# Spatial gating in a decoder trunk: mixing issued between the u tiles, layer-norm weight and bias moved behind it

### What is the reference?

```python
def sgu_mixer(h, w_in, ln_g, ln_b, w_s, b_s, w_out):
    u, v = jnp.split(jax.nn.gelu(h @ w_in, approximate=False), 2, axis=-1)   # each 3072 wide
    v = layer_norm(v, ln_g, ln_b)
    s = chunk_spatial_mix(v.reshape(bsz, L, A_GROUPS, A_GROUP_DIM), w_s, b_s).reshape(bsz, L, A_HALF)
    return (u * s) @ w_out, v        # the samples' v rows are an output of the kernel

def chunk_spatial_mix(v, w_s, b_s):  # in blocks of 128 positions, 8 groups of 384 features
    w = jnp.where(causal[None], w_s, 0.0)
    s = jnp.einsum('gij,bnjgd->bnigd', w, vp) + b_s.T[None, None, :, :, None]
```

### What does the change do?

In layers 0 and 3 the 48 tiles, the mix and the splitting are now one list written out by hand for each engine, and no loop.

- **Mix between tiles.** Behind u tile 4 to 8 (tiles 28 to 32 of 48) PE mixes two chunks each, behind the later ones one each (`MIX_AFTER`), into the two `TURN` banks. DVE reads a chunk at the start of its next step (`unmix`), multiplies by u in place in `feat` (`gate`), and makes `actl` in groups of four (`low`); ACT makes `acth` in groups of four at the end of a step (`high`).
- **Weight and bias of the layer norm behind the mix.** The weight is per feature, so it commutes with the mixing of positions: `s = g * (W v^) + (b * rowsum(W) + b_s)`. The rows come as 96 x 128 by two small DMAs of SP at the very start and are transposed once to columns (`lncols`). PE makes the row sums of W by a matmul with ones behind tile 12, DVE makes the 24 shift rows `ln_shift` in tiles 15 to 22. The `unmix` applies both. The two broadcast copies of 128 x 3072 are gone, and DVE's L970 with them.
- **Samples feature-major.** The samples' gelu goes to `vs` [128, 8, 24] and is never transposed. Mean and variance over the features are two matmuls with ones (behind tiles 24 and 26), the rest is small DVE operations on 192 elements. Their mix is a multiplication and an addition. For the output they are transposed by two PE transposes behind tile 31 and stored by two DMAs. POOL's three instructions are gone; POOL keeps the mask of the mixing weights.
- The mixing weights are transposed behind tile 8 and not after tile 47.

The order on PE at the end of layer 0's input projection, before: the last matmuls of tile 47 (`xh`, `xl` by `whi`, `wlo`), the end of the loop, then the mixing matrices `ws_nat` and the chunks.

The diff, cut to what the text speaks of:

```diff
-            add(("mix", layer), tile=HC, act=HC)
+            add(("mix", layer), act=HC)
...
+            for src, row in (("ln_a_g", 0), ("ln_a_b", 2 * HC)):
+                sp.dma_start(ln_rows[row:row + 2 * HC, :],
+                             A[src].rearrange("a (c p) -> (a c) p", p=P)).then_inc(ln_rows_landed, 16)
...
+        MIX_AFTER = {HC + u: [2 * u - 8, 2 * u - 7] if u < 9 else [u + 1] for u in range(4, HC - 1)}
+        MIX = TURN
...
-            pool.dma_start(ln_gain[:, :], A["ln_a_g"][s:s + 1, :].broadcast_to([P, HALF]))\
-                .then_inc(ln_landed, 16)
...
-            b_s = A["b_s_a"][s:s + 1]
-            for b in range(NBLK):
-                pool.dma_start(ws_bias[:, :, b * P:(b + 1) * P], b_s.broadcast_to([P, GROUPS, P]))\
-                    .then_inc(ws_bias_landed, 16)
...
+            pool.dma_start(ws_bias[:, :, :], A["b_s_a"][s:s + 1].broadcast_to([P, GROUPS, P]))\
+                .then_inc(ws_bias_landed, 16)
...
-            v, n = vts[:, :], 3 * s
-            pool.tensor_scalar(v, v, moments[0:NSAMP, NBLK, 0:1], lninv[0:NSAMP, NBLK:NBLK + 1],
-                               ALU.subtract, ALU.mult).then_inc(samples_normed, 1)
-            pool.wait_ge(samples_normed, n + 1)
-            pool.tensor_tensor(v, v, ln_gain[0:NSAMP, :], ALU.mult).then_inc(samples_normed, 1)
-            pool.wait_ge(samples_normed, n + 2)
-            pool.tensor_tensor(v, v, ln_bias[0:NSAMP, :], ALU.add).then_inc(samples_normed, 1)
...
+            def turn(m):
+                pe.wait_ge(func_done, at["func"] + m + 1)
+                need(pe, unturned, 2 * (at["turn"] + m - 1))
+                out = TURN[m % 2]
+                for b in range(NBLK):
+                    mm = pe.transpose(out[:, b * P:(b + 1) * P], gbuf[:, m % BANKS, b * P:(b + 1) * P],
+                                      ident[:, :])
+                mm.then_inc(turned, 1)
+            def mix(c):
+                g = c // GC
+                pe.wait_ge(ln_scaled, 2 * LN_STEPS * s + 2 * (c * P // LN_COLS) + 2)
+                need(pe, mix_read, HC * s + c - 1)
+                for b in range(NBLK):
+                    mm = pe.matmul(MIX[c % 2][:, b * P:(b + 1) * P], vt[:, b, c * P:(c + 1) * P],
+                                   ws_t[:, g, :], start=True, stop=True, skip_group_check=True)
+                mm.then_inc(mix_made, 1)
+            for i in range(2 * HC):
+                slot, half, j = i // 2 % SLOTS, i % 2, i % BANKS
+                pe.wait_ge(w_lo, 2 * at["piece"] + i + 1)
+                need(pe, bank_read, at["tile"] + i - BANKS + 1)
+                if i == 0:
+                    for c in range(DC):
+                        pe.wait_ge(xl_done, DC * new_norm + c + 1)
+                        mm = tile_mms(pe, ps[j], slot, half, [c], xh, xl, 0, DC)
+                elif i == HC:
+                    tile_mms(pe, ps[j], slot, half, range(4), xh, xl, 0, DC)
+                    turn(HC - 1)
+                    mm = tile_mms(pe, ps[j], slot, half, range(4, DC), xh, xl, 0, DC)
+                else:
+                    mm = tile_mms(pe, ps[j], slot, half, range(KC), xh, xl, 0, DC)
+                mm.then_inc(mm_done, 1)
...
+                if i == HC:
+                    pe.wait_ge(row_sum_done, 2 * (s + 1))
+                    pe.wait_ge(vs_done, HC * (s + 1))
+                    sgu_t.did(pe.matmul(ps[7][:, 0:NSAMP * HC], ones[:, 0:P], vs_all, start=True,
+                                        stop=True, skip_group_check=True), ("sum", s))
+                if i == HC + 2:
+                    sgu_v.wait(pe, ("sq", s))
+                    sgu_t.did(pe.matmul(ps[7][:, NSAMP * HC:2 * NSAMP * HC], ones[:, 0:P],
+                                        vs_sq[:, :, :].rearrange("p b c -> p (b c)"), start=True,
+                                        stop=True, skip_group_check=True), ("var", s))
+                if i == HC + 7:
+                    sgu_v.wait(pe, ("out", s))
+                    out = vs_out[:, :, :].rearrange("p b c -> p (b c)")
+                    for n, (lo, hi) in enumerate(VS_ROWS):
+                        mm = pe.transpose(ps[7][0:hi - lo, n * P:(n + 1) * P], out[:, lo:hi],
+                                          ident[:, :])
+                    sgu_t.did(mm, ("row", s))
+                for c in MIX_AFTER.get(i, ()):
+                    mix(c)
...
+            def unmix(c):
+                dve.wait_ge(mix_made, HC * s + c + 1)
+                dve.wait_ge(shift_done, HC * s + c + 1)
+                dve.scalar_tensor_tensor(
+                    out=prompt_cols(vt, c), in0=MIX[c % 2][:, 0:SEQ].rearrange("p (b t) -> p b t", b=NBLK),
+                    scalar=lncols[:, gain0 + c:gain0 + c + 1],
+                    in1=ln_shift[:, c:c + 1, :].broadcast_to([P, NBLK, P]), op0=ALU.mult,
+                    op1=ALU.add).then_inc(mix_read, 1)
+            def gate(c):
+                dve.wait_ge(func_done, at["func"] + HC + c + 1)
+                dve.wait_ge(mix_read, HC * s + c + 1)
+                u = feat[:, c, 0:SEQ].rearrange("p (b t) -> p b t", b=NBLK)
+                dve.tensor_tensor(u, u, prompt_cols(vt, c), ALU.mult).then_inc(gated, 1)
+                if c % 4 == 3 and c < 4 * VS_GROUPS or c >= 4 * VS_GROUPS:
+                    lo = c - 3 if c < 4 * VS_GROUPS else c
+                    if lo == 0:
+                        wv(dve, ("mix", s))
+                    us = feat[:, lo:c + 1, SEQ:TOK]
+                    dve.tensor_tensor(us, us, vs_mix[:, :, lo:c + 1].rearrange("p b c -> p c b"),
+                                      ALU.mult).then_inc(vs_gated, 1)
+            def low(c):
+                dve.wait_ge(ah_done, acts["act"] + c + 1)
+                dve.tensor_tensor(actl[:, c, :], feat[:, c, :], acth[:, c, :].bitcast(F32),
+                                  ALU.subtract).then_inc(al_done, 1)
...
+                ready = gates
+                while lows < gates and vs_gate(lows) <= vs_gate(gates - 1) and \
+                        (gates >= 4 * VS_GROUPS or lows < gates // 4 * 4):
+                    low(lows)
+                    lows += 1
+                for c in MIX_AFTER.get(i - 1, ()):
+                    unmix(c)
+                    unmixed += 1
+                while gates < min(unmixed, i - HC - 1):
+                    gate(gates)
+                    gates += 1
+                dve.wait_ge(mm_done, 2 * at["piece"] + i + 1)
+                need(dve, func_done, at["func"] + i - BANKS + 1)
+                if BANKS <= i < HC + BANKS:
+                    dve.wait_ge(vs_done, HC * s + i - BANKS + 1)
+                dve.tensor_tensor(tbuf[:, j, :], ps[j][:, 0:TOK], rinv[:, :], ALU.mult)\
+                    .then_inc(bank_read, 1)
+                split_lo(dve, 2 * (p + SLOTS) + half + 1, i // 2 % SLOTS, half, KC)
+                if i % 4 == 1 and 4 < i < HC:
+                    stats_of(i // 4 - 1)
...
+                for c in shift_chunks(i):
+                    dve.scalar_tensor_tensor(out=ln_shift[:, c, :], in0=row_sum[:, c // GC, :],
+                                             scalar=lncols[:, bias0 + c:bias0 + c + 1],
+                                             in1=ws_bias[:, c // GC, :], op0=ALU.mult, op1=ALU.add)\
+                        .then_inc(shift_done, 1)
+                for n in SAMPLE_AT.get(i, ()):
+                    sample_step(n)
+            while gates < HC:
+                gate(gates)
+                gates += 1
+            while lows < HC:
+                low(lows)
+                lows += 1
+        SAMPLE_AT = {HC + 1: (0, 1), HC + 3: (2,), HC + 4: (3,), HC + 5: (4,)}
...
+            def high(c):
+                act.wait_ge(gated, HC * s + c + 1)
+                act.wait_ge(vs_gated, VS_GATES * s + vs_gate(c))
+                if c == 0:
+                    act.wait_ge(shift_done, HC * (s + 1))
+                act.activation(acth[:, c, :], feat[:, c, :], ACT.Copy).then_inc(ah_done, 1)
...
+                if i == HC + 4:
+                    sgu_v.wait(act, ("var", s))
+                    sgu_s.did(act.activation(vs_std[:, :], vs_var[:, :], ACT.Sqrt, scale=1.0 / HALF,
+                                             bias=eps[:, :]), ("std", s))
+                split_hi(act, 16 * (p // 2 + 2), 2 * p + half + 1, i // 2 % SLOTS, half, KC)
+                act.wait_ge(bank_read, at["tile"] + i + 1)
+                if i < HC:
+                    need(act, turned, at["turn"] + i - BANKS + 1)
+                    act.activation(vs[:, :, i], tbuf[:, j, SEQ:TOK], ACT.Gelu).then_inc(vs_done, 1)
+                    act.activation(gbuf[:, j, 0:SEQ], tbuf[:, j, 0:SEQ], ACT.Gelu)\
+                        .then_inc(func_done, 1)
+                else:
+                    act.activation(feat[:, i - HC, :], tbuf[:, j, :], ACT.Gelu).then_inc(func_done, 1)
...
+                if HC + 2 <= i < HC + 2 + 2 * LN_STEPS:
+                    k = i - HC - 2
+                    if k == 0:
```

(13 more changed lines are left out.)

398 lines of the change are left out of this document (216 added, 182 removed).

### What did one profiled run look like?

How to read it: one execution, slowest core, us unless ns; L and a number is a source line. 1 busy time by engine, 2 the same in 40 slices (tenths; PEclk the granted TensorE clock), 3 DMA queues, 4 the chain that set the end, 5 groups by cost and what they waited for, 6 DMA issues and landing times.

```text
span 1790.9 us, 34799 instructions
## 1 busy us (share of the span) xinstructions
PE 1639.2 (92%) x12582; PEld 1559.9 (87%) x12582; DVE 1184.6 (66%) x1649; ACT 816.0 (46%) x1305; POOL 257.0 (14%) x216
## 2 busy tenths in 40 slices
PE   7988999999988879999996798999989899999996
PEld 6988899999977678999885358999989789999995
DVE  5677867666666777665679637666646875676653
ACT  5556435444445534443443324444446552454432
POOL 1050021001211320001245112001201400200000
PEclk9999999999999989999998799999989896999998
DMA  7435255555545725555677344555654351555551
GB/s 266 161 107 166 94 179 175 187 174 171 183 127 184 247 67 165 180 175 171 228 240 255 119 150 156 187 180 173 206 188 157 105 179 36 172 184 184 187 171 66
DMA packets 265841, 300.21 MB, mean 168 GB/s; under 512 B 6216, under 2 KB 256286, under 8 KB 265230
## 3 DMA queue, kind: packets, MB, share of 16 engines
q1 hardware_dynamic: 260124, 277.99, 47.3%
q0 software_dynamic: 5056, 21.00, 3.4%
q10 hardware_dynamic: 578, 0.08, 0.0%
HBM read 290.80 MB, written 8.25 MB: 167 GB/s over the span
## 4 chain that ended last, share of the span: by engine, by line
PE 69%; DVE 12%; issue 8%; DMA 5%; ACT 4%; DVEq 1%; POOL 1%; ACTq 0%; SPq 0%; POOLq 0%
PE banks L448 20%; PE banks L450 20%; PE banks L452 20%; DVE wlo L422 3%; PE banks L1002 2%; ACT whi L414 2%; DMA raw<-in_w_in_a 2%; PE banks L1709 1%; DMA raw<-in_w_down 1%; PE banks L1004 1%; DVE xg L560 1%; PE banks L476 1%; DVE vt L970 1%; DVE xl L566 1%; DVE sc L1677 1%
## 5 line engine op out<-in xcount | busy, mean ns | idle before, releaser
L422 DVE TENSOR_TENSOR wlo<-raw,whi 128x1024 fp32r<-128x1024 f32 (+1 forms) x480 | 632.7, 1323 | 335.7 <-ACT whi L414 334.7
L448 PE MATMUL banks<-xh,whi 128*128 128x264 f32 x2560 | 746.6, 292 | 37.8 <-DVE wlo L422 19.8
L414 ACT ACTIVATE whi<-raw 128x1024 fp32r<-128x1024 f32 (+1 forms) x480 | 497.3, 1043 | 588.8 <-PE banks L452 472.0
L450 PE MATMUL banks<-xl,whi 128*128 128x264 f32 x2560 | 733.1, 286 | 0.0
L452 PE MATMUL banks<-xh,wlo 128*128 128x264 f32 x2560 | 732.6, 286 | 0.0
L448 PEld LDWEIGHTS banks<-xh,whi 128*128 128x128 f32 x2560 | 490.3, 192 | 47.9 <-issue 23.1
L450 PEld LDWEIGHTS banks<-xl,whi 128*128 128x128 f32 x2560 | 490.7, 192 | 0.4
L452 PEld LDWEIGHTS banks<-xh,wlo 128*128 128x128 f32 x2560 | 487.9, 191 | 0.0
L448 PE MATMUL banks<-acth,whi 128*128 128x264 f32 x1216 | 349.9, 288 | 11.3 <-DVE actl L1391 10.2
L452 PE MATMUL banks<-acth,wlo 128*128 128x264 f32 x1216 | 347.7, 286 | 0.0
L450 PE MATMUL banks<-actl,whi 128*128 128x264 f32 x1216 | 347.7, 286 | 0.0
(11 more groups left out here) (249 smaller groups left out, 1396.0 us busy)
## 6 DMA issues: line engine op xcount, KB each, us to landing
raw<-in_w_up SPq DMA_DIRECT2D x88, 1024.0 KB, 4.9
raw<-in_w_in_a SPq DMA_DIRECT2D x48, 1024.0 KB, 5.0
raw<-in_w_down SPq DMA_DIRECT2D x32, 1024.0 KB, 5.1
raw<-in_w_out_a SPq DMA_DIRECT2D x24, 1024.0 KB, 5.0
raw<-in_w_down SPq DMA_DIRECT2D x16, 768.0 KB, 4.3
raw<-in_w_in_b SPq DMA_DIRECT2D x12, 1024.0 KB, 5.1
raw<-in_w_in_c SPq DMA_DIRECT2D x12, 1024.0 KB, 5.1
pages<-in_cache_k SPq DMA_DIRECT2D x16, 512.0 KB, 6.5
```

What stands on the lines that cost most here:

```text
L414: act.activation(whi[:, slot, 0:k, side], raw[:, slot, 0:k, side], ACT.Copy)\
L422: dve.tensor_tensor(wlo[:, slot, 0:k, side], raw[:, slot, 0:k, side], whi[:, slot, 0:k, side].bitcast(F32), ALU.subtract)\
L448: pe.matmul(bank[:, 0:TOK], whi[:, slot, c, side], rh[:, c0 + c, :], start=(c0 + c == 0), stop=False)
L450: pe.matmul(bank[:, 0:TOK], whi[:, slot, c, side], rl[:, c0 + c, :], start=False, stop=False)
```

### How fast was the old version?

| what | value |
|---|---|
| median of 3 runs | 1808.76 us |
| the three runs | 1808.76, 1809.82, 1794.01 us |
| span of the profiled execution | 1790.9 us |
| PE, DVE, ACT, POOL busy | 1639.2, 1184.6, 816.0, 257.0 us |
| mean granted PE clock of the span | 0.952 |

### What did the forecast say?

PE's tiles were taken to bound the kernel. Terms -23.5 - 41.2 - 11.1 + 2 x 0.3 + 0.8 = -74.4 us gave span 1716.5, plus 17.9 a median of 1734.4 us (1726 to 1742; wider range 1712 to 1762).

### What happened to the run time?

Change in run time: -4.9%.

The changed kernel takes **1711.34 us** (median of 4 runs, 1709.14 to 1713.31) against 1801.38 us of the kernel before on the same chip (4 runs, 1793.34 to 1809.82). The ratio is 0.951, with a 95% interval of 0.946 to 0.956. Of the four runs of the kernel before two lie near 1809 us and two near 1794, and beside either pair alone the changed kernel is at 0.946 or 0.954. The profiled execution has a span of 1708.9 us (forecast 1716.5) and took 1711.01 us itself.

The account below looks back on a forecast made before the run.

Parts of the forecast that it names:

- three places where PE did not run tiles at full clock: Around layers 0 and 3: the mix stage, the u half beside POOL's operations, and layer 3's hole behind tile 2.
- v half: Tiles before the u half: one transpose fewer saves 2.3 us, added transposes and matmuls cost more, net +0.3 us a layer.
- u half and mix: Tile 23's end to the output projection: 89.0 us after; gains 23.5 us in layer 0, 41.2 in layer 3 with clock.
- 24 x 0.64 = 15.4 us: PE's mixing of 24 chunks in the u half, four instructions at 0.64 us a chunk, the two narrow ones dropped.
- mixing instructions 0.16 us apart: Sign in the u half that would show the forecast: PE's mixing instructions at 0.16 us apart.
- The stalls: PE's waits in the u half: about 1 us for `vs_sq`, 0.7 and 0.8 for chunks; 2.6 us taken, bounds 0 and 12.
- Layer 3's hole: PE's gap between tiles 2 and 4 of layer 3, laid to POOL's copies: 11.1 us, all gained (bounds 6 and 11).
- SP's two issues: Two more small copies issued by SP ahead of the first weight piece: +0.8 us on the chain.
- the 17.9 us by which the median lay above the span: Offset from span to median of the runs shown (1808.8 us), added to span 1716.5 us to give 1734.4.
- the first rival: Both mix stages were slow in the median run, so the change removes layer 0's low clock too: 1719.6 us, chance 0.2.
- The handovers: Rival: mix chunks wait for DVE reads behind `wlo`; 15 tiles a layer lose 0.5 us: 1749 us, chance 0.22.
- The clock did not fall in the u half: Denies the rival that PE's clock falls there, 3.5 us a tile, up to 1902 us; chance 0.02.

Follow-up runs that it names:

- by the order: Changed kernel with all 24 chunks mixed behind tile 47 and none between the u tiles: 1747.23 us, 0.970 of the kernel before.

### Why was the prediction right, and where it was off?

**What bounds the kernel: right.** All three places where PE did not run tiles at full clock are gone from the windows, and each was tied to its cause by a run: the mix stage (33.2 us by the order, 1742.1 - 1708.9), POOL's operations (2 x 15.4 = 30.8), the copies (about 10 to 11). These were measured from different starting points and need not add up exactly; they give 75 of the 82.0 us. The stages of the run with the chunks behind tile 47, read against the kernel before, show where the rest lies. Its span is 48.8 us shorter: 30.4 in the two u halves, 10.6 in layer 3's v half, and 7.2 behind tile 47, where layer 3 takes 12.0 less (its mix stage at clock 0.72 and not 0.56) and layer 0 takes 4.7 more (0.68 and not 1.00). So the rest lies behind tile 47, where the stages' clocks differ; it was not isolated further.

**v half: right.** 68.5 us from tile 2 to 23; forecast 67.9 + 0.3. The three `ln_shift` of a tile take 0.87 us and not up to 1.2.

**u half and mix: right in kind, one term mis-sized.** Forecast 89.0 us, measured 85.6 and 85.2. The step that failed is "24 x 0.64 = 15.4 us": I took the price of a chunk from a chain in which its instructions alternated with narrow ones. In the stream a chunk costs 3.38 - 2.90 = 0.48 us, so 24 cost about 11.5 us, 4 less a layer; mixing instructions 0.16 us apart, one of the signs named, did not come. The stalls came to 1.1 + 2.2 + 0.2 = 3.5 us for the forecast 2.6; the first was called to 0.1 us, the chunks' 2.2 stood for 1.5.

**Layer 3's hole: right; SP's two issues: not shown.** 11.1 us forecast; 17.60 - 6.24 = 11.4 seen in the trace, and 9.9 when the copies came back. The start is 0.8 us later in this pair (forecast 0.8), but it varies by as much between profiles: the first `rinv` comes at 29.6 to 30.5 us with and without these two issues (once, with POOL's load put back, at 32.0).

**The sum against the span: 7.6 us short.** -82.0 for -74.4: 3.7 us in layer 0 and 2.8 in layer 3, both mostly the chunk's price, and 1.2 in parts that the change leaves alone.

**From the span to the median: wrong, and the larger error.** The prediction carried the 17.9 us by which the median lay above the span over to the changed kernel. But an execution takes only some 2 us more than its own span: 1711.01 against 1708.9, and runs of the kernel before at 1790.2 us have a span of 1788.5. So the two runs near 1809 us that were shown were not the profiled kind with an overhead; they were executions of another length. (The third, 1794.0, with 3.1 us above the span, was near the profiled kind, and the prediction names it.) Over all comparisons the kernel before showed three levels, near 1772, 1790 and 1809 us, with mean clocks of 0.962, 0.951 and 0.938. The profile of before is of the middle one, with the low clock in layer 3's mix stage alone. That the level of 1809 has it in both is what the first rival says, with a chance of 0.2; it gave 1719.6 us. It is argued from the levels, 18 to 19 us apart, which is about what a slow mix stage costs in the profiles (117.8 against 100.1 us, 118.2 against 100.6; the rival had put 15.4 on it). It is argued, too, from a profile of the kernel without POOL's operations, where both mix stages were at a low clock and whose 1780.3 us are 1809 less the two times 15.4 (1778); its other run, 1764.9, is 5 us above what the same sum gives for one slow stage. No execution of the kernel before at 1809 us was profiled. The changed kernel has only one level (mean clock 0.966 to 0.969 in 16 runs), so its median is the profiled span and 2.4 us: 15.5 us lower than carried over. With the 7.6 us of the span this is the whole distance from 1734.4 to 1711.3.

**How much of it was luck.** The forecast's own band, 1726 to 1742 with a chance of 0.48, missed. What came is the first rival less the 7.6 us of the span, 1719.6 - 7.6 = 1712.0. The mechanisms in the span were called; that the median came out beside the lower end of the range is owed to a rival that got 0.2, in the same direction as the chunk's price.

**The rivals.** The handovers do hold PE back, but for 2.2 us a layer at two tiles and not at fifteen. With the copies gone the weight pieces landed in time (5.1 us). The clock did not fall in the u half of the changed kernel, with or without doubled chunks. The Trainium skill ("TensorE: Matmul & The Clock Gate", A second HAM failure mode) tells of a kernel whose short idles between groups of matmuls made the clock oscillate; that is not borne out here: 1.00 from 105 to 215 us with 3.5 us of waits.

**What is left open.** Why the clock falls in the mix stage of some executions. It was 1.00 and 0.56 in layers 0 and 3 of one profile with the same code, 0.60 and 1.00 in another, and 1.00 in both layers of the one without the samples' matmul, where DVE paces PE. In the u halves shown it was down around PE's waits beside POOL's operations. Putting the mix between tiles took away the stage, not the reason.

### What carries over to other kernels?

A stage in which the matrix engine is paced by another engine can cost more than its idle time: here its clock fell there in some executions and stayed low behind it (0.56, then 0.65), 18 us each time. The same work put between the tiles of a long stream cost its columns only (0.105 us per 128-column fp32 instruction here), where each handover's read was not queued behind a group of other work on the reading engine. Look at what a "slack" engine does to its neighbour: 25 us of POOL work on 8 partitions, on nobody's data path, cost 15 us a layer, part of it by a clock that fell while PE waited. And compare a profile's own time with the runs before carrying an offset over: an offset of 1% was another kind of execution, and the changed kernel has none of that kind.

### What did the hardware show that I had not expected?

- A DVE operation with both inputs in SBUF that starts beside a POOL operation waits for it: 7.39 us for a `wlo` of 1.22, 4.17 us for one of 192 elements that takes 0.36. In the kernel before it ends 1.09 us behind POOL's multiplication and addition, and 1.5 us ahead of the recorded end of the subtract-multiply operation; beside the two put back in the changed kernel, 0.2 and 1.1 us ahead.
- Executions of the kernel before fall into levels 18 to 19 us apart, with the mean clock telling them apart (0.962, 0.951, 0.938); the kernel with the mix between its tiles has one (0.966 to 0.969).
- Two 8-column instructions behind four of 128 columns take 0.31 us, and the four take 0.64 us; without them the four take 0.52, and in the stream 0.42.
- With POOL's operations put back, PE was busy 1.38 us from 115 to 120 and 0.75 us from 120 to 125. Its clock was 0.50 from 120 to 130 us and 1.00 again from 130 to 135.
- Beside 3 MB of row copies a 1 MB weight piece landed in 13.6 us in the median, in 5.1 without them, and from 5.1 to 9.3 us, also in the median, when the copies were put back in the changed kernel.
